# Scatter and gather change places around the transposes in a loop over expert steps

## What was changed

TensorE now goes through gate/up, scatter of step n-1, transposes, gather of step n+1, down projection. The waits move with the operations: the scatter waits by itself for the copies that the gather waited for. On ScalarE the copy of the gathered rows goes behind the copies of the transposes; VectorE's program stays as it was.

```diff
--- before.py
+++ after.py
@@ -1181,19 +1181,17 @@
                     mm.then_inc(S(f"gu{h}_done{l}"), 1)
 
 
-                pe.wait_ge(S(f"y_read{l}"), n + 1)
-                pe.wait_ge(S(f"y_read_dve{l}"), n + 1)
-                gather(n + 1)
+                pe.wait_ge(S(f"tG{l}"), n + 1)
+                scatter(n - 1).then_inc(S(f"scattered{l}"), 1)
 
                 pe.wait_ge(S(f"gates{l}"), n + 1)
-                pe.wait_ge(S(f"tG{l}"), n + 1)
                 for s in range(NS):
                     pe.transpose(ps[:, 7, (2 + s) * P:(3 + s) * P], gsel[:, 0, s, :], ident)
                 pe.wait_ge(S(f"hid{l}"), n + 1)
                 for f in range(2):
                     mm = pe.transpose(ps[:, 7, f * P:(f + 1) * P], hid[:, 1, f * P:(f + 1) * P], ident)
                 mm.then_inc(S(f"turned{l}"), 1)
-                scatter(n - 1).then_inc(S(f"scattered{l}"), 1)
+                gather(n + 1)
 
                 pe.wait_ge(S(f"tH{l}"), n + 1)
                 pe.wait_ge(S(f"xg_act{l}"), n + 2)
@@ -1535,11 +1533,11 @@
             with act.Fori(0, steps) as n:
                 act.wait_ge(S(f"gu1_done{l}"), n + 2)
                 A(hid[:, 0, :], ps[:, 6, 0:256], ACT.Exp, scale=-1.0).then_inc(S(f"gate_exp{l}"), 1)
-                gathered(n + 1)
                 act.wait_ge(S(f"turned{l}"), n + 1)
                 A(tH, ps[:, 7, 0:256], ACT.Copy).then_inc(S(f"tH{l}"), 1)
                 act.wait_ge(S(f"scattered{l}"), n + 1)
                 A(tG, ps[:, 7, 256:512], ACT.Copy).then_inc(S(f"tG{l}"), 1)
+                gathered(n + 1)
                 act.wait_ge(S(f"down{l}"), n * 2 + 3)
                 A(ysb[:, 0:512], ps[:, 4, :], ACT.Copy).then_inc(S(f"y_read{l}"), 1)
```

## The program it belongs to

```python
def hier_moe(h, rg_w, rg_b, re_w, re_b, w_gate, w_up, w_down):
    ...
    eid = g_idx[:, None] * EXPERTS_PER_GROUP + top_i
    gates = jnp.sum(jax.nn.one_hot(eid, N_EXPERTS, dtype=F32) * w_sel[..., None], axis=1)
    hid = jax.nn.silu(jnp.einsum('nd,edf->nef', hf, w_gate)) * jnp.einsum('nd,edf->nef', hf, w_up)
    out = jnp.einsum('nef,efd->nd', hid * gates[..., None].astype(hid.dtype), w_down)
    return out.reshape(nb, nt, d).astype(h.dtype)
```

## Where the time went without the edit

| | before |
|---|---|
| median of 3 runs | 1016.66 us (1015.84 to 1019.05) |
| profiled execution, time | 1016.61 us |
| profiled execution, span | 1014.8 us |
| TensorE busy | 868.4 us, 86% |
| VectorE, ScalarE busy | 477.9 us, 187.6 us |
| gathers in the loop of layer 0 start at (us) | 461.30, 479.40, 497.49, 515.58, 539.51, 566.85, 592.94 |
| gathers in the loop of layer 1 start at (us) | 835.34, 853.43, 871.52, 894.76, 912.86, 937.57, 956.98, 982.12 |

### Its profile

The page is one execution under the profiler, slowest core; times in us unless marked ns, Lnnn a source line. Parts: engine busy times, 40 slices in busy tenths (PEclk is TensorE's granted clock), DMA queues, the critical chain, the costliest instruction groups (busy, mean ns, idle before and its releaser), DMA issues.

```text
span 1014.8 us, 14238 instructions
## 1 busy us (share of the span) xinstructions
PE 868.4 (86%) x5128; PEld 521.1 (51%) x5128; DVE 477.9 (47%) x1209; ACT 187.6 (18%) x505; POOL 41.9 (4%) x62
## 2 busy tenths in 40 slices
PE   3799989999999899559997785999788679998983
PEld 1587857787777764524433332444554434333430
DVE  1244778878744854633422225100755614322425
ACT  0125621222212210201110002001721101110100
POOL 1000320000010000000000001000000000000000
PEclk9899999999999999689999887999789579998987
DMA  9921298464444210296999935643001396999971
GB/s 370 420 96 63 87 358 344 169 232 185 171 171 166 104 43 23 88 360 266 354 377 422 422 158 182 263 149 159 1 1 48 112 422 238 371 383 394 423 304 41
DMA packets 28779, 226.81 MB, mean 224 GB/s; under 512 B 4072, under 2 KB 4488, under 8 KB 7744
## 3 DMA queue, kind: packets, MB, share of 16 engines
q1 hardware_dynamic: 25216, 214.57, 53.0%
q0 software_dynamic: 3520, 11.66, 3.4%
HBM read 286.74 MB, written 2.39 MB: 285 GB/s over the span
## 4 chain that ended last, share of the span: by engine, by line
PE 65%; DMA 15%; DVE 10%; SPq 5%; issue 3%; ACT 2%; DVEq 0%; ACTq 0%
DMA arena<-in_w_exp 13%; PE ps L1222 8%; PE ps L875 8%; PE ps L1178 7%; PE ps L982 5%; PE ps L772 4%; PE ps L1163 4%; PE ps L822 4%; PE ps L1152 3%; PE ps L801 3%; PE ps L1206 3%; SPq L636 3%; DMA arena<-in_mod_w 2%; PE ps L1294 1%; PE ps L990 1%
## 5 line engine op out<-in xcount | busy, mean ns | idle before, releaser
L1178 PE MATMUL ps<-arena 128*32 128x512 f32 x960 | 129.4, 692 | 44.6 <-DMA arena<-in_w_exp 44.6
L1178 PEld LDWEIGHTS ps<-arena 128*32 128x32 f32 x960 | 32.7, 125 | 137.1 <-issue 79.1
L1331 ACT ACTIVATE arena<-ps 128x256 f32<-128x256 f32 (+1 forms) x122 | 48.0, 428 | 225.7 <-PE ps L801 130.6
L1222 PE MATMUL ps<-arena 128*128 128x512 f32 x192 | 85.6, 607 | 3.8 <-ACT arena L1339 3.8
L875 PE MATMUL ps<-arena 128*128 128x256 f32 x368 | 81.5, 380 | 1.5 <-ACT arena L1339 1.5
L2185 DVE TENSOR_SCALAR arena<-arena 128x256 f32<-128x256 f32 x15 | 4.4, 296 | 166.0 <-ACT arena L1537 166.0
L875 PEld LDWEIGHTS ps<-arena 128*128 128x128 f32 x368 | 69.1, 189 | 14.2 <-ACT arena L1339 1.9
L801 PE MATMUL ps<-arena 128*128 128x128 f32 x368 | 61.5, 309 | 17.4 <-DVE arena L1661 8.2
L1152 PEld LDWEIGHTS ps<-arena 128*128 128x128 f32 x544 | 62.1, 192 | 15.9 <-issue 13.6
L772 PE MATMUL ps<-arena 128*32 128x512 f32 x384 | 52.9, 657 | 19.0 <-DMA arena<-in_cst 12.8
L982 PE MATMUL ps<-arena 128*128 128x192 f32 x320 | 65.9, 354 | 2.8 <-issue 1.3
(11 more groups left out here) (299 smaller groups left out, 1035.1 us busy)
## 6 DMA issues: line engine op xcount, KB each, us to landing
arena<-in_w_exp SPq DMA_DIRECT2D x180, 1024.0 KB
arena<-in_mod_w SPq DMA_DIRECT2D x24, 2048.0 KB, 7.8
arena<-in_od_in_w SPq DMA_DIRECT2D x6, 2048.0 KB, 7.9
arena<-in_ev_in_w SPq DMA_DIRECT2D x5, 2048.0 KB, 28.6
arena<-in_ev_out_w SPq DMA_DIRECT2D x2, 2048.0 KB, 7.3
arena<-gate_rows POOLq DMA_DIRECT2D x8, 512.0 KB, 4.3
arena<-in_ln POOLq DMA_DIRECT2D x4, 1024.0 KB, 4.9
arena<-in_od_out_w SPq DMA_DIRECT2D x2, 2048.0 KB, 7.9
```

Source lines behind the costliest of these rows:

```text
L1178: mm = pe.matmul(ps[32 * c:32 * c + 32, 6, :], xg[:, k, 32 * c:32 * c + 32], EW[:, c, k * 512:(k + 1) * 512], start=(k == 0), stop=(k == K ...
L1222: mm = pe.matmul(BK.bank(key), hT[:, k, s * T:(s + 1) * T], slot(("odin", c))[:, k, :], start=(k == 0), stop=(k == KT - 1))
L1331: BK.drained_by(A(out, take(key)[:, 0:n], ACT.Copy), key)
```

## Expected

The prediction took TensorE to set the pace wherever weights are there in time. Eight steps paying 0.95 us each, 7.6 us together, with nothing from steps that wait for weights, gave 1024.2 us, range 1020.0 to 1027.5.

## On the chip

The edit hardly moved the run time (+0.48%).

The changed kernel takes 1021.45 us (median of 17 runs, 1015.74 to 1029.14), the kernel before beside it 1017.71 us (17 runs, 1011.02 to 1021.87). The ratio is 1.0048, 95% interval 1.0025 to 1.0072: slower by 4.9 us, between 2.5 and 7.3 us. The prediction was 1024.2 us, within 1020.0 to 1027.5.

The account below looks back on a forecast made before the run.

Parts of the forecast that it names:

- Where TensorE waits: Ahead of the transposes: the scatter, 3.53 us, is as long as the SiLU chain, so the transposes start when they did.
- The price of the wait: Ahead of the down projection: VectorE's copy of the second half is uncovered, adding 0.9 to 1.0 us to each step.
- Which steps pay: In the expert loop: six intervals of about 18.1 us and each layer's last step pay, 8 x 0.95 = 7.6 us.
- The steps behind a weight wait: Steps ending in a wait for weights, such as 3.53 us, absorb the delay and add nothing to the sum.
- way to the other side: Gate/up behind shorter waits: five steps regain some 2 us each, 10 against 7.6, about 1014 us; over 0.3% faster: 0.06.

## Review

### Why the prediction came out right, with one term left at nothing

**The main cause.** The kernel is 4.9 us slower because the gather now stands directly ahead of the down projection, which needs the PSUM banks that the gather filled. VectorE's 0.69 us copy of the second bank, which ran beneath the scatter before, now stands open: TensorE idled 14.9 us for it in 15 steps, 0.99 us each time but the first. Eight of the steps became 8.5 us longer by it; the other seven, which wait for weights, became 4.1 us shorter. With the new order kept, and the first half of the down projection waiting for the first bank's copy alone, the time was 0.998 of the kernel before (0.9952 to 1.0008). With the old order kept and a copy of that size put behind the scatter, it was 1.0051 (1.0022 to 1.0081), as with the change (1.0048).

**Where TensorE waits, right.** The prediction said that the scatter is as long as the SiLU chain and so nothing is lost ahead of the transposes. They followed 3.54 us behind the scatter's start, without idle time, as the chain ended.

**The price of the wait, nearly right.** It was taken from the last scatter of a layer, which idled 0.91 us behind a copy of the same size, and put at 0.95 us for a step. The idle time was 0.99 us, and a dense step (one whose weights are there in time) grew from 18.09 to 19.15 us, by 1.06 us: before, the down projection began while the last matmul of the scatter was still running.

**Which steps pay, right.** Six dense steps and the two last ones were named; each became 1.05 to 1.15 us longer, 8.5 us together where 7.6 were forecast. The VectorE work that comes behind the copy stayed hidden beneath the down projection: in the step shown it ended 1.1 us ahead of the down projection's end.

**The steps behind a weight wait, mis-sized.** They were counted as zero, on the ground that a wait for weights absorbs the delay. That ground held: where such a wait followed a dense step, the weights arrived 18.68, 18.25 and 18.17 us behind the end of the gate/up before in the old kernel, and 18.48, 18.26 and 18.13 us in the new one. But the seven steps took 4.1 us less than before (165.75 against 169.86 us), and with 8.5 us paid that leaves 4.4 us. The prediction had this mechanism, a faster gate/up behind a shorter wait, only as its way to the other side, at 10 us; it acted, at less than half that size. That the time came out within the range owes something to luck: the wait was priced 0.9 us too low in the sum, and the 4.1 us that came back were left out, two errors with opposite signs.

How it acts is seen in the granted clock. The columns of the next rows are the stretch, its length, the busy time of PE, PEld, DVE, ACT and POOL, the granted TensorE clock, the DMA share and GB/s. Gate/up runs in two halves, and the second waits for weights of its own. First the kernel before, a weight wait and the second half of gate/up behind it:

```profile
core 0: us, PE busy (x) PEld busy (x) DVE busy (x) ACT busy (x) POOL busy (x), PEclk, DMA share, GB/s
927.58:931.03 3.45, 0.00 (x0) 0.00 (x0) 0.00 (x0) 0.00 (x0) 0.00 (x0) 0.88 1.01 423
931.03:937.57 6.54, 6.54 (x33) 1.40 (x33) 0.00 (x0) 0.00 (x0) 0.00 (x0) 0.54 1.02 425
```

And the same step after, with one more half:

```profile
937.24:939.58 2.34, 0.01 (x1) 0.01 (x1) 0.00 (x0) 0.00 (x0) 0.00 (x0) 1.00 1.01 420
939.58:943.10 3.52, 3.52 (x32) 0.93 (x32) 0.00 (x0) 0.00 (x0) 0.00 (x0) 1.00 1.02 424
961.96:967.07 5.11, 5.11 (x33) 1.15 (x33) 0.00 (x0) 0.00 (x0) 0.00 (x0) 0.69 1.02 423
```

Before, the engine stood for 3.45 us; the clock had begun to fall within the wait (0.88), and the half behind it ran at 0.54, mostly at the lower level of 1.2 GHz, for 6.54 us. After, the wait was 2.34 us, because 0.99 us of delay stood ahead of it, the clock stayed at 1.00 (2.4 GHz), and the half took 3.65 us. The Trainium skill, in "TensorE: Matmul & The Clock Gate", section "What's actually happening", says that the low clock is the default and activity releases it. These rows agree as far as they go: 0.54 in the half behind the longer idle stretch, 1.00 in the half behind the shorter one.

It is no accident of one trace. In two kernels without the wait (before, and the new order with the split wait) the seven steps take 169.86 and 169.58 us, in two with it (after, and the old order with the copy put in) 165.75 and 165.66 us. The mean granted clock over all runs is 0.916 (26 runs) and 0.917 (12) without it, 0.923 (17) and 0.923 (12) with it.

Not every shorter wait helps. In layer 1 a half behind 2.48 us took 5.10 us, and that behind 3.02 us 5.18 us. Nor does every fast half help. Where several steps in a row wait for weights, the loads ran without a pause (from the first to the last arrival of such a row in layer 1 the DMA share was 1.01 at 422 GB/s, before and after), and the weights arrived at the same spacing whatever TensorE did: in layer 1 22.38 and 22.36 us before, 22.38 and 22.37 us after, and between 22.36 and 22.39 us in the other three kernels. A half that ends early there only waits longer for the next weights: the step that grew from 19.41 to 23.92 us lies behind the one that fell from 24.71 to 21.70. What comes back is what the half behind the last wait of such a row saves: 2.77 us in layer 1 (from 6.35 to 3.58 us, counted to the next operation) and 1.15 us in layer 0 (6.42 to 5.27), 3.9 of the 4.1 us. The way to the other side counted five steps; only three halves stand behind a last wait, and the third of them, a single one in layer 1, took 4.99 us before and 5.03 us after, counted alike. With two copies put in, 1.58 us idle in each step, the steps behind weight waits gave back 2.9 us of 13.2, not more: the same two halves gained the same, and the third step became 1.0 us longer. What decides between a fast and a slow half at waits of 2.2 to 2.8 us stays open.

### What to carry to other kernels

Before two operations change places, see what each of them covers: here the gather hid the SiLU chain, and the scatter hid the copy of the gather's result. After the change the scatter hides the chain, but nothing stands between the gather and the user of its banks to hide the copy. If the order is wanted all the same, let the user wait for each bank by itself, so that its first half covers the copy of the second. Steps that wait for data are not worth zero in a sum: look at the clock behind their waits, and at whether another such wait follows, for there a faster half only waits longer.

The Trainium skill, in "PSUM — Partial Sum Buffer", section "PSUM bank collisions raise a hardware error", asks for a guard by bank and partition quadrant. A wait for each bank keeps to that, and the kernel that waited so took 0.998 of the time of the kernel before; no run here shows a collision.

### What the runs showed that was not expected

An idle microsecond in the middle of a step paid for part of itself later. With it, the mean granted clock of the whole program rose from 0.916 to 0.923, and TensorE's busy time in the profiled executions fell from 868.4 to 864.9 us with the same 5128 matmuls. In the step shown, 0.99 us idle ahead of the down projection and 2.34 us ahead of gate/up left the clock at 1.00, where 3.45 us in one piece brought it down to 0.54. That is no rule: in another step of the same kernel, 0.99 us and then 2.48 us idle were followed by a half at 0.70.

The second surprise is the spacing of the weights. Among steps that wait for them one behind the other it was the same within 0.03 us in all five kernels of this record (22.36 to 22.39 us in layer 1), at a slow clock and a fast one, so that only the last half of such a row could return time.
